# Two modulation sums moved from VectorE to TensorE, and four weight loads issued later

### What is the reference?

```python
mod = silu(c) @ ada_w + ada_b              # shift and scale among its parts
u   = rms_norm(x, norm1_g) * (1 + scale1) + shift1
out = u @ w_in                             # cut into queries, keys, values, gates
# keys and values of the compressed branch: windows of 32 tokens,
# plus cmp_pos, through cmp_k_w1, cmp_k_w2 (cmp_v_w1, cmp_v_w2 for values)
```

### Which lines change?

Units 2 and 3 are summed on TensorE. The scaled input is spread to 32 equal columns (`wide`, divided by 32), and each of the eight rows `k` of a unit is a product into the column group `k % 4` of a bank. VectorE copies the bank back (`keep_sums`), and the old `spread_out` follows. Unit 2 is summed in the middle of half step 0, unit 3 after it. Units 2 and 3 are loaded in two pieces in place of four. The four loads of the compression weights are issued behind the third half's weights, and the position rows after them.

```diff
-PIECES = [[(0, 4), (4, 8)]] + [[(2 * j, 2 * j + 2) for j in range(4)]] * 3
+PIECES = [[(0, 4), (4, 8)], [(2 * j, 2 * j + 2) for j in range(4)], [(0, 4), (4, 8)], [(0, 4), (4, 8)]]
+WIDE = 32
...
+        wide = s.sb("fr_wide", [P, KD, WIDE])
...
+        mod_col = [0, 0, 0, 4]
+        sum_ps = {2: E2, 3: bank[3]}
...
                 weights(1)
-                for i, n in enumerate("kv"):
-                    sp.wait_ge(summed, 1)
-                    for f in range(2):
-                        sp.dma_start(w1[i][64 * f:64 * f + 64, :, :],
-                                     A[f"cmp_{n}_w1"][0].rearrange("(j d) h -> d j h", d=HD)).then_inc(cw_in, 16)
...
                     weights(i)
                     if i == 2:
+                        sp.wait_ge(summed, 1)
+                        for n, w1_of in zip("kv", w1):
+                            for f in range(2):
+                                sp.dma_start(w1_of[64 * f:64 * f + 64, :, :],
+                                             A[f"cmp_{n}_w1"][0].rearrange("(j d) h -> d j h", d=HD)).then_inc(cw_in, 16)
                         sp.wait_ge(turned, KD)
-                        sp.wait_ge(summed, 4)
+                        sp.wait_ge(rows_summed, 2)
...
+                def keep_sums(u):
+                    dve.wait_ge(rows_summed, u - 1)
+                    dve.wait_ge(spread, u - 1)
+                    v.tensor_copy(acc[u % 2][:, :], sum_ps[u][:, :]).then_inc(sums_kept, 1)
...
+                v.tensor_scalar(wide[:, :, :], bcast(M[0].sc[:, :], WIDE), 1.0 / WIDE, None, ALU.mult).then_inc(wide_ready, 1)
...
                 to_columns(1)
-                for j in range(4):
-                    add_part(2, j)
-                    u_low(j)
-                add_up(3)
+                u_low(0)
+                u_low(1)
+                u_low(2)
+                u_low(3)
+                keep_sums(2)
+                to_columns(2)
+                keep_sums(3)
                 w_low_of(1)
-                to_columns(2)
                 to_columns(3)
...
+                def sum_rows(u):
+                    if u == 2:
+                        pe.wait_ge(wide_ready, 1)
+                        pe.wait_ge(columns, 1)
+                    else:
+                        pe.wait_ge(out_act, 4)
+                    for j, (k0, k1) in enumerate(PIECES[u]):
+                        pe.wait_ge(ada_in[u][j], 16)
+                        for k in range(k0, k1):
+                            g = k % 4
+                            mm = nc.tensor.matmul(sum_ps[u][WIDE * g:WIDE * g + WIDE, :], wide[:, k, :], wbuf[u][:, k, :],
+                                                  start=(j == 0), stop=(j == 1))
+                    mm.then_inc(rows_summed, 1)
...
                 def spread_out(u):
-                    pe.wait_ge(summed, u + 1)
-                    if u >= 2:
-                        pe.wait_ge(columns, u if u == 3 else 1)
+                    if u < 2:
+                        pe.wait_ge(summed, u + 1)
+                    else:
+                        pe.wait_ge(sums_kept, u - 1)
...
                         kk = 4 * i + k
+                        if kk == 2:
+                            sum_rows(2)
                         pe.wait_ge(low_dve, kk + 1)
...
                 first_half(0)
+                sum_rows(3)
                 spread_out(2)
                 for k in range(4, KD):
+                    if k == KD - 1:
+                        pe.wait_ge(sums_kept, 2)
```

More of the change, by code:

```diff
@@ L530, in front @@
         own, summed, spread, columns, cols_kept = [sem(n) for n in ("own", "summed", "spread", "columns", "cols_kept")]
+        wide_ready, rows_summed, sums_kept = [sem(n) for n in ("wide", "rows_summed", "sums_kept")]
         squares, var_ready, rstd_ready, xn_ready, turned = [sem(n) for n in ("squares", "var", "rstd", "xn", "turned")]
@@ L632, in _ @@
                 pool.tensor_tensor(rstd[:, :], ssq[:, :], C.neghalf[:, 0:NT], ALU.pow).then_inc(rstd_ready, 1)
-                pool.wait_ge(summed, 3)
+                pool.wait_ge(rows_summed, 1)
                 ch2.link(pool.memset(B.ksz[:, :, :], 0.0))
@@ L636, in _ @@
                 pool.wait_ge(turned, KD)
-                pool.wait_ge(summed, 4)
+                pool.wait_ge(rows_summed, 2)
                 ch3 = Chain(pool, late_cleared)
@@ L792, in add_part @@
                     dve.wait_ge(ada_in[u][j], 16)
-                    if j == 0 and u >= 2:
-                        dve.wait_ge(spread, u - 1)
                     for k in range(*PIECES[u][j]):
@@ L818, in to_columns @@
                     if m == 0:
-                        v.tensor_tensor(M[0].shift[0][:, c], mod_ps[u][:, 0:4], bias, ALU.add).then_inc(columns, 1)
+                        v.tensor_tensor(M[0].shift[0][:, c], mod_ps[u][:, mod_col[u]:mod_col[u] + 4], bias, ALU.add).then_inc(columns, 1)
                     else:
-                        ch.link(v.tensor_tensor(t_[:, :], mod_ps[u][:, 0:4], bias, ALU.add))
+                        ch.link(v.tensor_tensor(t_[:, :], mod_ps[u][:, mod_col[u]:mod_col[u] + 4], bias, ALU.add))
                         v.scalar_tensor_tensor(out=M[0].scale[0][:, c], in0=t_[:, :], scalar=1.0,
@@ L1042, in _ @@
             def _(pe):
+                def sum_rows(u):
[11 more added lines that the diff above has]
+                    mm.then_inc(rows_summed, 1)
                 def spread_out(u):
-                    pe.wait_ge(summed, u + 1)
-                    if u >= 2:
-                        pe.wait_ge(columns, u if u == 3 else 1)
+                    if u < 2:
+                        pe.wait_ge(summed, u + 1)
+                    else:
+                        pe.wait_ge(sums_kept, u - 1)
                     for k in range(4):
-                        mm = nc.tensor.matmul(mod_ps[u][:, k:k + 1], acc[u % 2][:, P * k:P * k + P], C.ones[:, 0:1],
+                        mm = nc.tensor.matmul(mod_ps[u][:, mod_col[u] + k:mod_col[u] + k + 1], acc[u % 2][:, P * k:P * k + P], C.ones[:, 0:1],
                                               start=True, stop=True)
```

### What did one profiled run look like?

The page is one execution under the profiler, slowest core; times in us unless marked ns, Lnnn a source line. Parts: engine busy times, 40 slices in busy tenths (PEclk is TensorE's granted clock), DMA queues, the critical chain, the costliest instruction groups (busy, mean ns, idle before and its releaser), DMA issues. The chain is left out here.

```text
span 1789.7 us, 21660 instructions
## 1 busy us (share of the span) xinstructions
PE 1676.2 (94%) x8246; PEld 1148.9 (64%) x8247; DVE 776.4 (43%) x1339; ACT 500.7 (28%) x821; POOL 190.5 (11%) x250
## 2 busy tenths in 40 slices
PE   6999999999999999999999999989999999999982
PEld 4788887766777878878887778778833333333321
DVE  7345224768676688423335455454621111111114
ACT  4322324546323212222224433253211011111101
POOL 1020000000112122200003000001211011110101
PEclk9999999989999999999999999999999999999996
DMA  9423220025444677422221222127799999999995
GB/s 309 116 71 118 94 94 1 1 78 180 173 153 164 215 239 246 151 71 94 94 94 36 89 76 71 48 98 300 314 378 424 423 424 424 425 424 425 424 418 210
DMA packets 114500, 366.34 MB, mean 205 GB/s; under 512 B 21723, under 2 KB 24967, under 8 KB 89807
## 3 DMA queue, kind: packets, MB, share of 16 engines
q1 hardware_dynamic: 108219, 355.45, 52.7%
q0 software_dynamic: 5760, 9.02, 1.4%
q10 hardware_dynamic: 404, 0.30, 0.1%
HBM read 359.85 MB, written 16.84 MB: 210 GB/s over the span
## 5 line engine op out<-in xcount | busy, mean ns | idle before, releaser
L2505 PE MATMUL x_upa<-x_ring,x_Ta 128*64 128x512 f32 x608 | 135.1, 593 | 12.1 <-DMA x_ring<-in_w_expert_up_dram 12.1
L2505 PE MATMUL x_gpa<-x_ring,x_Ta 128*64 128x512 f32 x608 | 135.8, 599 | 4.8 <-DMA x_ring<-in_w_expert_gate_dram 3.1
L2505 PEld LDWEIGHTS x_upa<-x_ring,x_Ta 128*64 128x64 f32 x608 | 46.6, 137 | 97.9 <-issue 97.9
L2505 PEld LDWEIGHTS x_gpa<-x_ring,x_Ta 128*64 128x64 f32 x608 | 46.2, 138 | 90.7 <-issue 88.8
L374 DVE TENSOR_TENSOR p_lo<-p_raw,p_hi 128x2048 fp32r<-128x2048 f32 (+1 forms) x20 | 44.8, 2238 | 137.0 <-ACT p_hi L687 137.0
L381 PE MATMUL fr_p<-p_hi,u_high 128*128 128x512 f32 x224 | 89.1, 398 | 0.0
L382 PE MATMUL fr_p<-p_lo,u_high 128*128 128x512 f32 x224 | 88.0, 393 | 0.0
L383 PE MATMUL fr_p<-p_hi,u_low 128*128 128x512 f32 x224 | 88.0, 393 | 0.0
L2567 ACT ACTIVATE x_siga<-x_gpa 128x512 f32<-128x512 f32 x19 | 11.3, 597 | 241.6 <-PE x_gpa L2505 241.6
L2530 PE MATMUL x_y0a<-x_ring,x_aTa 128*64 128x512 f32 x304 | 72.9, 600 | 5.1 <-ACT x_aTa L2572 4.5
L687 ACT ACTIVATE p_hi<-p_raw 128x2048 fp32r<-128x2048 f32 (+1 forms) x20 | 37.4, 1872 | 125.0 <-DMA p_raw<-in_w_in_dram 125.0
(11 more groups left out here) (886 smaller groups left out, 3979.9 us busy)
## 6 DMA issues: line engine op xcount, KB each, us to landing
x_ring<-in_w_expert_up_dram SPq DMA_DIRECT2D x64, 1024.0 KB, 28.1
x_ring<-in_w_expert_down_dram SPq DMA_DIRECT2D x64, 1024.0 KB, 27.7
x_ring<-in_w_expert_gate_dram SPq DMA_DIRECT2D x64, 1024.0 KB, 26.9
p_raw<-in_w_in_dram SPq DMA_DIRECT2D x18, 1024.0 KB, 5.1
adaw0m<-in_w_ada_dram SPq DMA_DIRECT2D x6, 2048.0 KB
adaw1m<-in_w_ada_dram SPq DMA_DIRECT2D x6, 2048.0 KB, 9.2
ada_first<-in_ada_w_dram SPq DMA_DIRECT2D x8, 1024.0 KB, 5.3
w_raw0m<-in_mlp_w_dram SPq DMA_DIRECT2D x8, 1024.0 KB, 7.2
```

What stands on the lines that cost most here:

```text
L2505: mm = nc.tensor.matmul(ps[CAP * f:CAP * f + CAP, :], self.xT[:, k, CAP * f:CAP * f + CAP], w[m + f][k // 4][:, k % 4, :], start=(k == 0), ...
```

### How fast was the old version?

| | |
|---|---|
| median of three runs | 1795.55 us |
| lowest, highest | 1788.09, 1799.62 us |
| profiled execution's span | 1789.7 us |
| TensorE busy | 1676.2 us (94%) |
| VectorE busy | 776.4 us (43%) |
| ScalarE busy | 500.7 us (28%) |
| TensorE busy, 28 to 40 us / 40 to 50 us / 50 to 60 us | 12.00 / 6.75 / 10.00 us |
| granted clock in the same stretches | 1.00 / 0.89 / 0.94 |
| VectorE busy in the same stretches | 11.20 / 8.13 / 3.39 us |

### Did it help?

The kernel needs nearly the same time, 0.25% more.

The changed kernel took 1801.03 us (median of 20 runs, 1796.66 to 1808.17); the kernel before took 1796.61 us in as many runs (1788.09 to 1802.17). The ratio is 1.0025, 95% interval 1.0013 to 1.0036: slower by about 4.4 us. The profiled execution's span is 1798.2 us, against 1789.7 us before. In the other runs a span is 1.8 us shorter than the timed value of the same execution, so this profile of before is a quick one, some 5 us under its median, and the two spans must not simply be subtracted.

The account below looks back on a forecast made before the run. TensorE was taken to set the pace where the change acts. Sums adding 3.3 us, less 3.7 us saved, plus up to 1.5 us for position rows, were put at about +0.5 us; forecast 1795.5 us, between 1788 and 1803.

Parts of the forecast that it names:

- to end the sum where the third half step begins: Terms counted only around the second half step, from near 40 us to the third's start at 59.19 us.
- about +0.5 us, 0.03%: Whole kernel: net of all terms, slower by about 0.5 us, below the 11.5 us spread of three runs.
- the 1% on which the forecast put 0.96: Whole kernel: time stays within 1% of before, chance 0.96; over 1% faster 0.02, over 1% slower 0.02.
- 3.3 us of sums: Second half step: both sums on TensorE add 3.3 us, at 1.6 us each.
- 3.7 us saved: Second half step: the 2.1 us wait and half of the fillers' 3.26 us come off.
- 0 to 1.5 us for the position rows: Start of third half step: position rows, queued behind the compression weights, may cost up to 1.5 us.
- the four groups of 32 columns that a sum writes run side by side: Sums on TensorE: sixteen passes of 0.41 us, four at a time, take 1.6 us a sum.
- TensorE's wait of 2.1 us for the third unit's columns: Second half step: this wait, 2.08 us in the trace before and behind VectorE's two sums, is counted as saved.
- a busier TensorE keeps its clock up: Second half step: filler passes, 0.82 us at the lower clock, halve, saving half of 3.26 us.
- the second half step ends about where it ended: End of second half step: 3.3 us added stands against 3.7 us saved, so its end hardly moves.
- the position rows land around 60 us: Third half step's rows: asked for at 47.4 us before, now behind the compression weights, landing around 60 us.
- The strongest way to slower: Sums on TensorE: column groups run serially, 6.6 us a sum, 10 us more, and clock falls: about 1807 us.

### Why was the prediction wrong?

The main cause of the loss is not in the work that was moved. The two sums add 32 matrix passes, each with a weight load, to TensorE's program. Further on, at 82 to 96 us, TensorE runs 256 passes of 31 ns for the compressed branch, and there it needs its next block of instructions. That block's load waits behind 1 MB of weights that was asked for as the small passes began, so TensorE runs out of instructions; with 32 passes more ahead it runs out 32 passes sooner, pauses for 1.41 us instead of 0.53, and its clock falls to the lower level. In the traces that stretch became 3.87 us longer; the medians of the whole kernel differ by 4.4 us. It is shown by adding and by taking away: 32 idle passes alone in the kernel before gave the pause, the low clock and 1.0018 of its time (1.0003 to 1.0034), and with the weights held until the stretch was through the same kernel had neither and gave 0.9987 (0.9972 to 1.0002).

The step that failed was to end the sum where the third half step begins, at 59 us: what lies behind it was taken as shifted by what the front lost, "about +0.5 us, 0.03%", and a change there was put at nothing without a reason. The runs showed +3.87 us there. The time of 1801.03 us lay in the range of 1788 to 1803, and the move of 0.25% within the 1% on which the forecast put 0.96, but that is the width of the range, 15 us: no term of the sum named what made the kernel slower. Nor do the parts of the sum give its total. They are 3.3 us of sums, less 3.7 us saved, and 0 to 1.5 us for the position rows, so -0.4 to +1.1 us; and the 1795.5 us that was forecast adds none of the 0.5 to the 1795.55 us before. Point by point:

- That the four groups of 32 columns that a sum writes run side by side, at 1.6 us a sum: right in kind, 1.93 and 1.92 us. The two took 3.85 us instead of 3.3.
- That TensorE's wait of 2.1 us for the third unit's columns goes: it went, in all four traces with the sums on TensorE. In the four with the sums on VectorE it is 0.96 to 3.23 us, so 2.1 was one draw.
- That a busier TensorE keeps its clock up, so that half of the 3.26 us of the filler products (they feed nothing) is saved: they saved 0.86 us of the 1.6 reckoned. The clock did not stay up; its low stretch was 3.4 us long in both traces and began 1.5 us later in the changed kernel (49.3 instead of 47.8 us), so that more of it fell on the second half step.
- That the second half step ends about where it ended: right in the changed kernel's trace, where the lag inside it (how much later its passes start than in the trace of before) was 0.52 us, and with the compression weights loaded at their old place (0.04 us). It was 1.4 us in the changed kernel with the sixth half's weights held, and 2.1 us with both edits, so this step swings by more than the sum's total.
- That the position rows land around 60 us: right, 60.35 us in the changed kernel. That they cost up to 1.5 us: they kept TensorE for 0.57 us in the changed kernel's profile, but for 1.86 us in that of the changed kernel with the weights held, where a low clock behind the wait made it 3.5 us. The moved loads alone gave 1.0008 (0.9990 to 1.0025), without such a wait in their trace, so what they cost in the time is not settled.
- The strongest way to slower, the groups of columns one after another at 6.6 us a sum: it did not happen.

There was a sign in the trace of before: the second 128 of the small passes stood still for 0.53 us with "issue" as the reason, where no semaphore was missing and 1 MB of weights had just passed. A pause that nothing explains, in a place that is passed at 31 ns a pass, is one that another number of instructions can move.

The Trainium skill, on the page Runtime: NRT & Kernel Launch, section Instruction fetch mechanics, says that a long program is streamed in blocks of 16 KiB (256 instructions) by a queue of the sequencer's own, and that the cost of crossing a block's edge is "mostly hidden". The packets here have that size, and a median of 256 instructions lies between two of them. Hidden the cost was elsewhere in the program; in this one stretch a pause of 0.53 to 1.63 us showed in all five traces in which the weights stood ahead of the block, and none in the three in which they were held.

What stays open. In the two profiles compared first the lag grows by another 3.5 us between 580 and 760 us. The kernel with the 32 passes and held weights shows +4.8 us in the same place against the same trace, and was not slower than before in its timed runs. So this is more likely the quick profile of before (span 1789.7 us, where 1794.8 would match the median) than the change; it was not tested by itself. The only two traces that pause and keep the clock up are of quick executions too (that one, and the moved loads alone at 1793.49 us, median 1797.04); whether the clock falls there in a slower execution of the kernel before was not seen. Holding the weights in the kernel before, with nothing added, was not run, so the 0.9987 includes what the hold saves by itself (with it the stretch was 0.71 us shorter than before). In the changed kernel the hold brought the ratio from 1.0025 (1.0013 to 1.0036) to 1.0013 (0.9996 to 1.0030); these overlap, so how much of the 4.4 us the pause makes up there is shown by the traces and not by the time. Why the instruction block has to wait until the weights have passed was not tested either, only that it does.

### What carries over to other kernels?

Instructions added to an engine move the edges of its instruction blocks in what follows (here 32 passes more moved the pause 32 passes forward); where a dense run of very short passes meets a large load, look for pauses marked "issue" in the trace before, and count what the change adds ahead of them. Keep a large load from being issued at the start of such a run: holding one load of 1 MB for about 8 us (its packets from 91.76 us instead of 83.47, in the kernel before with 32 passes added) took the pause away and cost nothing that the traces show. And compare two traces by the lag of matched instructions: it told in one reading that the loss was not where the change was.

### What did the runs show of the hardware?

- TensorE can run out of instructions. In the kernels with 32 passes more, the packet with the next block of instructions started 1.94 to 2.00 us after the run of 256 short passes began where 1 MB of weights was held back, and 4.36 to 4.65 us after where it was not. In all five traces without the hold it started within 0.33 us of the end of the weights' last packet; there TensorE went on 2.44 to 2.65 us after the packet's start. In each of these five it is the only pause of TensorE's passes above 0.3 us that is put down to "issue", in a program with 75 such packets.
- In the traces with a pause of 0.53 and 0.82 us the clock stayed up; in those with 1.14, 1.41 and 1.63 us it fell to the lower level, at which a pass of the same products took 57 ns instead of 31.
- Four column groups of 32 columns in fp32 gave 3.6 times the pace of one full-width pass (sixteen passes of 512 in 1.93 us, one alone 0.43 us; they start in fours within 0.02 us). The Trainium skill, on the page TensorE: Matmul & The Clock Gate, Part 3, section Measured speedup vs the span model, has 2.38 times for three column tiles; four column tiles by themselves are not on the page, and the 3.6 measured here lies between that and four.
